# A hybrid diffusion layer on eight cores: the work items from the first statistics to the last rows in another order

**Profile.** How to read it: one execution, slowest core, us unless ns; L and a number is a source line. 1 busy time by engine, 2 the same in 40 slices (tenths; PEclk the granted TensorE clock), 3 DMA queues, 4 the chain that set the end, 5 groups by cost and what they waited for, 6 DMA issues and landing times.

```text
span 258.5 us, 5128 instructions; the slowest of 8 cores (254.1 to 258.5 us)
## 1 busy us (share of the span) xinstructions
PE 210.0 (81%) x1646; PEld 113.6 (44%) x1646; DVE 160.3 (62%) x331; ACT 136.1 (53%) x235; POOL 86.7 (34%) x112
## 2 busy tenths in 40 slices
PE   0006188989999999999989999999998999998840
PEld 0003144446544645445435455465444455654410
DVE  0010813377719422577579886978578888878795
ACT  0036020387838126528448554583668688778532
POOL 7930000000000006332356497797355234233100
PEclk9999569799999999999999999999999999999995
DMA  5999999999999401991110573999999942045404
GB/s 133 180 184 163 163 170 242 241 175 314 172 208 163 74 35 15 159 159 39 41 43 0 112 136 56 238 234 168 219 187 144 153 113 85 18 158 203 192 3 164
DMA packets 18362, 36.56 MB, mean 141 GB/s; under 512 B 3933, under 2 KB 5152, under 8 KB 18336
## 3 DMA queue, kind: packets, MB, share of 16 engines
q0 software_dynamic: 12448, 21.52, 50.2%
q1 hardware_dynamic: 5616, 13.66, 17.5%
q10 hardware_dynamic: 272, 1.05, 1.8%
HBM read 47.26 MB, written 5.77 MB: 205 GB/s over the span
## 4 chain that ended last, share of the span: by engine, by line
PE 56%; DMA 16%; DVE 13%; issue 7%; POOL 4%; ACT 3%; DVEq 0%; ACTq 0%; POOLq 0%
PE psb L507 52%; DMA arena<-wmod 16%; DVE arena L999 3%; PE psb L768 3%; DVE arena L1137 1%; DVE arena L1232 1%; POOL arena L1302 1%; ACT arena L826 1%; DVE arena L1249 1%; POOL arena L1373 1%; POOL arena L1371 1%; DVE arena L1285 1%; DVE arena L1263 1%; PE psb L717 1%; POOL arena L1356 1%
## 5 line engine op out<-in xcount | busy, mean ns | idle before, releaser
L507 PE MATMUL psb<-arena 128*128 128x512 bf16 (+8 forms) x1310 | 192.5, 305 | 37.9 <-ACT arena L810 20.6
L507 PEld LDWEIGHTS psb<-arena 128*128 128x128 bf16 (+3 forms) x1310 | 95.3, 98 | 128.9 <-issue 61.4
L955 ACT ACTIVATE arena<-psb 128x1024 bf16<-128x1024 f32 x32 | 31.4, 1021 | 6.5 <-PE psb L507 6.4
L1336 POOL MEMSET arena<- 128x1024 bf16 x3 | 2.7, 951 | 81.5 <-PE psb L507 81.5
L999 DVE TENSOR_TENSOR arena<-arena 128x512 f32<-128x512 f32 (+1 forms) x32 | 15.3, 550 | 13.4 <-ACT arena L819 13.4
L826 ACT ACTIVATE arena<-arena 128x256 bf16<-128x256 f32 (+1 forms) x21 | 12.8, 681 | 20.7 <-DVE arena L1022 19.2
L1363 POOL TENSOR_TENSOR arena<-arena 128x512 f32<-128x512 f32 x12 | 15.8, 1330 | 11.6 <-DVE arena L1129 11.6
L1347 POOL TENSOR_TENSOR arena<-arena 128x512 bf16<-128x512 f32 (+1 forms) x12 | 13.2, 1109 | 18.5 <-DVE arena L1115 18.5
L768 PE MATMUL psb<-arena 128*128 128x129 bf16 x256 | 18.2, 220 | 1.3 <-ACT arena L955 1.3
L768 PEld LDWEIGHTS psb<-arena 128*128 128x128 bf16 x256 | 15.1, 98 | 5.6 <-issue 4.0
L1373 POOL TENSOR_TENSOR arena<-arena 128x4 f32<-128x4 f32 x13 | 13.6, 1047 | 1.9
(11 more groups left out here) (112 smaller groups left out, 243.9 us busy)
## 6 DMA issues: line engine op xcount, KB each, us to landing
arena<-wmod POOLq DMA_DIRECT2D x6, 1024.0 KB, 22.6
arena<-win POOLq DMA_DIRECT2D x6, 1024.0 KB, 32.3
arena<-xtm SPq DMA_DIRECT2D x6, 512.0 KB, 4.0
arena<-xT POOLq DMA_DIRECT2D x4, 512.0 KB, 44.0
arena<-xT POOLq DMA_DIRECT2D x2, 1024.0 KB, 56.3
arena<-wout POOLq DMA_DIRECT2D x2, 1024.0 KB, 11.0
yp<-arena SPq DMA_DIRECT2D x4, 512.0 KB, 3.6
arena<-wab POOLq DMA_DIRECT2D x2, 544.0 KB, 36.4
```

The lines of the kernel that those rows point to most:

```text
L507: return nc.tensor.matmul(out, lhsT=lhsT, rhs=rhs, start=start, stop=stop)
L955: a.activation(out=E[n % 4], in_=psb2(it), func=AF.Exp, scale=SCALE_ATT).then_inc(EV[it][0], 1)
```

**Starting point.**

- median of three runs: 259.02 us
- the profiled execution's own time: 259.59 us
- its span on the slowest core (core 1): 258.5 us
- TensorE (PE) busy: 210.0 us, 81%
- VectorE (DVE) busy: 160.3 us, 62%
- ScalarE (ACT) busy: 136.1 us, 53%
- GpSimd (POOL) busy: 86.7 us, 34%

**Computes.**

```python
def reference(...):
    h = rmsnorm(xp, norm_gain) * (1.0 + sc) + sh          # sh, sc, gt = split(silu(c_ctx) @ w_mod + b_mod)
    gq, gk, gv, g_f, g_b, dq, dk, dv, gate = project(h, w_in, w_gla_alpha, b_gla_alpha)
    o_gla, s_f, s_b = gla_bidirectional(gq, gk, gv, g_f, g_b, zero_state, zero_state)
    o_diff = diff_attention(dq, dk, dv, lam)              # two softmax maps a head, p0 - lam * p1
    xp = xp + gt * merge_heads(o_gla, o_diff, gate, ...)  # norms, silu(gate), output projection
    ...
    h = rmsnorm(xs, norm_gain) * (1.0 + sc[:, None, :]) + sh[:, None, :]   # sh, sc, gt from c
    ...                                                   # scan from the cached states
    dq, dk = apply_axial_rope(dq), apply_axial_rope(dk)
    k_all, v_all = concatenate([cache_k, dk]), concatenate([cache_v, dv])
    o_diff = diff_attention(dq, k_all, v_all, lam)
    xs = xs + gt * merge_heads(...)
    return rmsnorm(xp, final_gain), rmsnorm(xs, final_gain), new_k, new_v, s_f, s_b
```

**Change tried.** The list that work_order returns is replaced by another with the same items. The instructions of an item and the rules by which it waits stay; banks are given out by the same rule along the new list. The core of the diff, its beginning and end:

```diff
@@ -75,38 +75,38 @@
-        ("sq", 0), ("st", 0), ("rs", 0), ("xn", 0), ("md", 0), ("md", 2), ("mt", 0), ("h", 0, 0), ("kh",), ("md", 1), ("wu", 0), ("md", 3),
-        ("wu", 1), ("mt", 1), ("h", 0, 1), ("sq", 1), ("wu", 2), ("st", 1), ("rs", 1), ("xn", 1), ("h", 1, 2), ("gq", 0, 0), ("ab", 0), ("gq", 1, 0),
-        ("ab", 1), ("sq", 2), ("ab", 2), ("ab", 3), ("ab", 4), ("tr", 0), ("gq", 0, 1), ("st", 2), ("rs", 2), ("xn", 2), ("ab", 5), ("h", 2, 2),
...
-        ("ot", 3, 1), ("av", 2, 2, 0), ("av", 2, 2, 1), ("fn", 0), ("hs", "s", 1), ("qk", 2, 2, 3), ("qk", 2, 2, 4), ("oa", 1), ("fs", 1),
-        ("av", 2, 2, 2), ("hp", "s", 1), ("op", 2), ("oa", 2), ("qk", 2, 2, 5), ("fn", 1), ("av", 2, 2, 3), ("av", 2, 2, 4), ("ot", "s", 1),
-        ("qk", 2, 3, 0), ("qk", 2, 3, 1), ("av", 2, 2, 5), ("ap", 2, 2), ("fs", 2), ("op", 3), ("oa", 3), ("hs", "s", 2), ("qk", 2, 3, 2),
-        ("qk", 2, 3, 3), ("av", 2, 3, 0), ("av", 2, 3, 1), ("fs", 3), ("fn", 2), ("qk", 2, 3, 4), ("hp", "s", 2), ("av", 2, 3, 2), ("qk", 2, 3, 5),
-        ("av", 2, 3, 3), ("av", 2, 3, 4), ("ot", "s", 2), ("fn", 3), ("av", 2, 3, 5), ("ap", 2, 3), ("hs", "s", 3), ("op", 4), ("hp", "s", 3),
-        ("oa", 4), ("op", 5), ("ot", "s", 3), ("oq", 4), ("oa", 5), ("oq", 5), ("fs", 4), ("fs", 5), ("fn", 4), ("fn", 5),
+        ("st", 0), ("sq", 0), ("mt", 0), ("xn", 0), ("rs", 0), ("md", 0), ("h", 0, 0), ("mt", 1), ("sq", 1), ("h", 0, 1), ("md", 2), ("rs", 1),
+        ("xn", 1), ("kh",), ("wu", 0), ("wu", 1), ("md", 1), ("md", 3), ("h", 1, 2), ("st", 1), ("gq", 0, 0), ("gq", 1, 0), ("ab", 0), ("ab", 1),
+        ("sq", 2), ("ab", 2), ("ab", 3), ("ab", 4), ("tr", 0), ("lr", 0), ("ab", 5), ("tr", 1), ("gq", 0, 1), ("rs", 2), ("tr", 2), ("lr", 1),
+        ("tr", 3), ("st", 2), ("tr", 4), ("wu", 2), ("xn", 2), ("h", 2, 2), ("lr", 2), ("gq", 1, 1), ("gv", 0), ("gv", 1), ("sq", 3), ("gv", 2),
...
+        ("ap", 2, 1), ("av", 2, 1, 3), ("w8",), ("av", 2, 1, 4), ("av", 2, 1, 5), ("qk", 2, 2, 1), ("qk", 2, 2, 2), ("fs", 0), ("op", 1),
+        ("hs", "s", 1), ("ot", 2, 1), ("ot", 3, 1), ("oa", 1), ("av", 2, 2, 0), ("hp", "s", 1), ("av", 2, 2, 1), ("qk", 2, 2, 3), ("fs", 1),
+        ("fn", 0), ("qk", 2, 2, 4), ("op", 2), ("oa", 2), ("qk", 2, 2, 5), ("qk", 2, 3, 0), ("av", 2, 2, 2), ("av", 2, 2, 3), ("av", 2, 2, 4),
+        ("ot", "s", 1), ("ap", 2, 2), ("fs", 2), ("av", 2, 2, 5), ("fn", 1), ("hs", "s", 2), ("qk", 2, 3, 1), ("qk", 2, 3, 2), ("op", 3), ("oa", 3),
+        ("qk", 2, 3, 3), ("qk", 2, 3, 4), ("fs", 3), ("av", 2, 3, 0), ("qk", 2, 3, 5), ("av", 2, 3, 1), ("av", 2, 3, 2), ("av", 2, 3, 3),
+        ("hp", "s", 2), ("fn", 2), ("ot", "s", 2), ("av", 2, 3, 4), ("av", 2, 3, 5), ("ap", 2, 3), ("fn", 3), ("hs", "s", 3), ("op", 4),
+        ("hp", "s", 3), ("oa", 4), ("op", 5), ("ot", "s", 3), ("oq", 4), ("oa", 5), ("fs", 4), ("fs", 5), ("oq", 5), ("fn", 4), ("fn", 5),
```

**Outcome.** Change in run time: +2.5%.

The kernel with the new order takes 265.34 us in the median (264.56 to 267.01), against 259.02 us. The ratio is 1.0252, with a 95% interval of 1.0208 to 1.0297: some 6.3 us slower.

What follows compares the result with a forecast made beforehand. Bounds: to about 57 us the chain from modulation weights through the second token block's statistics, then TensorE to 249 us. Sum: 259.0 + 0.9 (start) + 1.0 (spare matmuls) - 1.0 (order), or 260.0 us; range 256.5 to 263.0 us.

Steps and rivals of the forecast that it cites:

- The start loses 0.5 to 1.4 us: Up to the second token block's statistics: three moves lengthen the chain, ending it at 52.4 or 53.3 us instead of 51.9.
- five moved spare matmuls cost 1.0 us: On TensorE: the last five spare matmuls move into the stretch where it is full, adding 1.0 us.
- The chain of events: At the start: "xn" products near 29.9 us, memsets ending near 50.1, statistics near 52.4, or 53.3 at half the clock.
- The last value products stand further behind their exponentials: Last value products: more distance from their exponentials, where TensorE waited 1.28 us; counted with the rest as 1 us back.
- the rest of the order gives 1 us back: Remaining order of items, taken with the last value products: 1 us gained, entered as -1.0 in the sum.
- TensorE's 8 us of idle time: TensorE, 57 to 249 us: idle some 8 us; attention and output order might remove half, giving 257.0 us; faster, chance 0.28.
- The slower side: Whole kernel: the outcome that the new order is slower, given a chance of 0.44, with 260.0 us predicted.

**Why the prediction was wrong.**

The main cause of the slowdown: in the GLA and gate stretch (on TensorE, from the end of the last key projection ("dk", 3) to that of the first value product ("av", 0, 0, 0)) the new order runs VectorE's products of two SBUF tiles at the same time as POOL's products, and VectorE's wait until POOL's are through. The time that VectorE's instructions took beyond the shortest of their kind grew from 2.5 to 8.4 us, the stretch on TensorE from 48.3 to 53.5 us. With the old order put back in this stretch alone the kernel took 260.23 us, 1.0063 times the old kernel on the same chip, against 1.0252 with the whole change. With POOL's products cut to 8 of 128 columns the stretch took 46.8 us in the new order and 47.0 us in the old, so with POOL's products that short the order of these items costs nothing. With POOL kept busy as long, but mostly writing constants instead of reading, the stretch took 48.6 us in the new order.

- *The start loses 0.5 to 1.4 us, and five moved spare matmuls cost 1.0 us.* The chain of events was right, the two sizes were not. Event by event the trace of the slowest core lies within 1 us of the forecast: "xn" from 30.1 us (29.9 forecast), memsets to 50.6 (50.1), statistics to 52.6 (52.4 to 53.3). But the rows of the old kernel came from its latest core: in the median of the cores the statistics end 2.2 us later than before (51.1 against 48.9 us), and from there to ("dk", 3) the time grew by only 0.5 us. That both together lost 2.2 us, inside the 1.5 to 2.4 us of the forecast, is luck.
- *The last value products stand further behind their exponentials, and the rest of the order gives 1 us back.* This is the step that failed, by its size and sign: in place of 1 us gained, the order behind ("dk", 3) lost 3.0 us in the median. Attention and output rows did give back 2.1 us, though the wait for an exponential only fell from 1.28 to 1.00 us. But the forecast put the GLA and gate items into "the rest" and let nothing grow there, where the stretch lost 5.2 us. It looked for gains within TensorE's 8 us of idle time (9.0 us by the old trace, from 57 to 249 us) and took each VectorE instruction to last as long as before. The old trace had the sign: its products for qtil took 0.68 us beside one POOL product and 1.06 us beside another, and one for the decayed keys 1.76 us.
- *TensorE's waits in the new stretch.* None was forecast. Banks carry VectorE's delay to TensorE: 1.87 us at ("ga", 1) for a gate's bank, then 1.11, 0.77 and 1.17 us. After the first, the granted clock is at half of full speed, 1.2 instead of 2.4 GHz, for 3.4 us on six of eight cores; their stretch takes 53.5 to 53.6 us, that of the other two, with waits within 0.2 us of these, 52.1 us. So some 1.4 us of the 5.2 go with the clock.
- *The slower side.* It was forecast as the likeliest case and came true, but not for the reasons given. What was forecast adds up to nothing in the median (2.2 us lost up to ("dk", 3), 2.1 us given back in attention and output rows); the slowdown is the stretch that the forecast left out. 260.0 us (its terms add up to 259.9) was 5.3 us short. Besides the median core's loss, the slowest core waits 1.7 us at the first output row for the output weights.

With only this stretch's order put into the old list the kernel took 268.73 us, more than with the whole change, as that mixture met waits of its own. That is why the size rests on the stretches, not on adding up totals. With POOL kept busy by writing, the total was still 263.66 us, set by loads that came late on three cores behind the stretch; so the collisions' share is shown in the stretch and not in that total.

**What to carry to other kernels.**

An order of the same instructions is not free on an engine just because that engine has idle time: look at what runs on POOL while VectorE multiplies two SBUF tiles, and keep the two apart, or look whether one input can lie in PSUM, as the gates' does (no run here moved one). Compare each group's mean ns with its shortest instruction; where they differ, the group is waiting inside its own busy time, and no view of waits shows it. Test an order by stretches between like items on every core, since the total of the slowest core can hide a gain behind a late load.

**What the runs showed of the hardware.**

A VectorE product of two SBUF tiles, 512 columns wide, that began in the middle of a reading POOL product as wide ended 0.55 us behind it: the one that began at 155.84 us ended at 157.51, POOL's at 156.96; those of 144.61 and 146.01 ended at 146.08 and 147.66, POOL's at 145.54 and 147.11. With 256 columns on VectorE it was 0.28 us: the one of 189.69 us ended at 190.40, POOL's at 190.12. Two POOL products in a row can pass first: the one from 157.43 us took 3.14 us, while POOL's two ran from 157.73 to 160.02. Gates with one input in PSUM kept 0.68 us, also beside a POOL product (137.35 us, POOL's from 136.70 to 137.97), and beside POOL's fills the products stayed at 0.69 us.

The Trainium skill, "SBUF — State Buffer", section "Who interferes with whom", says that a VectorE instruction with two SBUF inputs contends with a GpSimd instruction that reads SBUF, and not with one that only writes it. The runs agree: 7.4 us for six products in the new order, 4.2 us beside fills. The same page of the Trainium skill, section "SBUF: two separate sides", says that whichever of the two starts first gets the shared pair of ports for its whole instruction. Most rows agree: in the new order VectorE's products at 119.63, 128.15, 131.15 and 168.80 us began 0.1 to 0.3 us ahead of a POOL product and kept 0.68 or 0.69 us. The row at 157.43 us doesn't show it: it stands 0.30 us ahead of POOL's first product and ended behind the second. But its record begins while VectorE's product before it still runs (to 157.51), and POOL was issuing a load from 156.91 to 157.71 us, so which came first there is open. In the old order the product at 149.64 us kept its 0.68 us on core 1, 0.01 us behind the start of POOL's, and POOL's took 1.72 us; on core 4 the same product (146.83 us, POOL's from 146.82) took 1.69 us. Where the records of both start that close, the first start in the trace does not tell who yields.
